# Turning the second token tile inside the first weight group, and the latents ahead of the memory, in a two-model transformer kernel

### What does this kernel compute?

```python
# first block, mixer
h = rms_norm(x, attn_norm_g)
proj = h @ w_in                                   # 1024 x 2496
c_q, c_kv, k_pe, rq, rk, rv, rg = split(proj)     # latents c_q (256), c_kv (128)
q  = rms_norm(c_q, mla_q_norm_g) @ mla_w_uq       # 256 x 768
kv = rms_norm(c_kv, mla_kv_norm_g) @ mla_w_ukv    # 128 x 1024
...
m  = rms_norm(mem, mem_norm_g)                    # memory, 256 x 1024
kv = m @ cross_w_kv                               # 1024 x 2048
...
# second block, in each of its two layers
x = x + mixer(rms_norm(x, mix_norm[layer]))
h = rms_norm(x, ffn_norm[layer])
x = x + (silu(h @ w_gate) * (h @ w_up)) @ w_down  # 1024 x 2816, twice, and 2816 x 1024
```

### Which lines change?

In the feed-forward stages the second tile's eight transposes are issued inside group 0, after the sixth of its eight k, behind a wait for every bank of D, rather than after the group. At the stage's start, TensorE waits for all D evictions but the last, unless the last job's bank is the one that group 0 fills. In the mixer the six latent transposes are issued before the memory's sixteen, and VectorE evicts the latents before the memory.

```diff
--- before.py
+++ after.py
@@ -736,15 +736,14 @@
             keep_running(pe, 9, width=P)
             rounded_linear(pe, "a", "w_in", "AD", [(0, 0), (0, 1), (1, 0), (1, 1)],
                            {(0, 1): lambda: norm_pe(pe, "a", tiles=(1,))})
-            if "B" in phases:
-                norm_pe(pe, "m", memx)
-
             for t in range(T):
                 pe.wait_ge(sem("cn"), 2 * (t + 1))
                 ps = fill(pe, "D", f"cT.{t}")
                 for k in range(3):
                     mm = nc.tensor.transpose(ps[:, k * P:(k + 1) * P], cn[:, t, k * P:(k + 1) * P], ident)
                 mm.then_inc(full["D"], 1)
+            if "B" in phases:
+                norm_pe(pe, "m", memx)
             await_moved(pe, "cT.1")
             uq, ukv = weights(pe, "w_uq", "uq.1.1"), weights(pe, "w_ukv", "ukv.1.1")
             for c, w_ in ((0, 512), (1, 256)):
@@ -1003,12 +1002,12 @@
                                                 ALU.mult).then_inc(sem("cn"), 1)
                         nc.vector.tensor_scalar(cn[:, t, QR:], proj[:, t, QR:QR + KVR], stat[:, 22 + t:23 + t], None,
                                                 ALU.mult).then_inc(sem("cn"), 1)
-            if "B" in phases:
-                norm_dve(dve, "m", "mem_norm_g", mT)
             for t in range(T):
                 ps = take(dve, "D", f"cT.{t}")
                 nc.vector.tensor_tensor(cT[:, :, t * P:(t + 1) * P], ps[:, 0:3 * P].rearrange("p (k n) -> p k n", k=3),
                                         bc(col("mla_q_norm_g", 3), P, 2), ALU.mult).then_inc(moved["D"], 1)
+            if "B" in phases:
+                norm_dve(dve, "m", "mem_norm_g", mT)
             for t in range(T):
                 nc.vector.tensor_copy(qk[:, t, 1, :, ND:], bc(proj[:, t, O["kpe"]:O["kpe"] + RD], H, 1)) \
                     .then_inc(sem("cn"), 1)
@@ -1892,7 +1891,7 @@
                 s_ = slice(piece * k, (piece + 1) * k)
                 split(h[:, s_], low_slot(j)[:, s_], low_slot(j, False)[:, s_], sem(f"cut_{u}"))
 
-            def gu3_pe(pe, i, middle):
+            def gu3_pe(pe, i, middle, at=KD // 2 - 1):
                 c, t = i // T, i % T
                 released[unit_at[f"{u}.gu.{c}"]] = f"{u}.gu.{T * c + T - 1}"
                 ps = fill(pe, "GU", f"{u}.gu.{i}")
@@ -1905,7 +1904,7 @@
                         pe.wait_ge(sem(f"cut_{u}"), cut_ready(j, kk // 2))
                     mm = three_passes(ps[:, :], (hTh[:, k, tok], hTl[:, k, tok]), (high_slot(j)[:, kk], low_slot(j)[:, kk]),
                                       k == 0, k == KD - 1)
-                    if k == KD // 2 - 1 and middle is not None:
+                    if k == at and middle is not None:
                         middle()
                 mm.then_inc(full["GU"], 1)
 
@@ -1932,15 +1931,24 @@
                                           c == 0 and k == 0, c == n - 1 and k == 1)
                 mm.then_inc(sem(f"down_{u}"), 1)
 
+            def second_tile(pe):
+                drained(pe, "D")
+                norm_pe(pe, u, tiles=(1,), ring="N")
+
             def f_pe(pe):
 
-                drained(pe, "D", "A")
+                last = filled["D"] - 1
+                if last % 4 == filled["GU"] % 2:
+                    drained(pe, "D")
+                else:
+                    pe.wait_ge(moved["D"], moves("D", last))
+                drained(pe, "A")
                 banks = fill(pe, "Y4", f"y_{u}")
                 for i in range(T * n + 1):
-                    if i == 1:
-                        norm_pe(pe, u, tiles=(1,), ring="N")
-                    if i < T * n:
-                        gu3_pe(pe, i, (lambda: tr3_pe(pe, i - 1)) if i else None)
+                    if i == 0:
+                        gu3_pe(pe, i, lambda: second_tile(pe), at=5)
+                    elif i < T * n:
+                        gu3_pe(pe, i, lambda: tr3_pe(pe, i - 1))
                     else:
                         tr3_pe(pe, i - 1)
                     if i:
```

### What did one profiled run look like?

The page is one execution under the profiler, slowest core; times in us unless marked ns, Lnnn a source line. Parts: engine busy times, 40 slices in busy tenths (PEclk is TensorE's granted clock), DMA queues, the critical chain, the costliest instruction groups (busy, mean ns, idle before and its releaser), DMA issues.

```text
span 1241.1 us, 20211 instructions
## 1 busy us (share of the span) xinstructions
PE 1135.4 (91%) x8575; PEld 861.6 (69%) x8575; DVE 750.5 (60%) x1209; ACT 302.0 (24%) x515; POOL 96.0 (8%) x88
## 2 busy tenths in 40 slices
PE   6999999999676779999999999899998889999998
PEld 5878847865333334996588888667878775788886
DVE  5678754442120115664788778677856457887785
ACT  5556234310010004333200000425345322000000
POOL 2011000000000000020000000000210541000000
PEclk9999999999897889999999999999899999999999
DMA  9650357189999998543855650334200428655600
GB/s 343 216 204 34 127 198 286 51 338 420 421 419 421 421 421 330 183 144 131 276 181 192 204 189 15 103 136 168 99 2 4 139 64 279 224 173 179 202 1 34
DMA packets 106944, 247.34 MB, mean 199 GB/s; under 512 B 7217, under 2 KB 61632, under 8 KB 94434
## 3 DMA queue, kind: packets, MB, share of 16 engines
q1 hardware_dynamic: 106660, 245.84, 54.3%
q0 software_dynamic: 144, 0.15, 0.1%
q10 hardware_dynamic: 46, 0.01, 0.0%
HBM read 244.93 MB, written 1.05 MB: 198 GB/s over the span
## 4 chain that ended last, share of the span: by engine, by line
PE 77%; DMA 10%; DVE 8%; SPq 2%; issue 2%; ACT 1%; POOL 0%; DVEq 0%
PE bank L502 16%; PE bank L504 16%; PE bank L503 16%; DMA arena<-expert_w_gate 6%; PE bank L360 5%; PE bank L1463 3%; PE bank L1478 2%; SPq L315 2%; PE bank L2605 2%; DMA const<-expert_w_gate 2%; PE bank L2586 1%; DMA arena<-cross_w_q 1%; DVE ring_w_rounded L548 1%; PE bank L2477 1%; PE bank L1916 1%
## 5 line engine op out<-in xcount | busy, mean ns | idle before, releaser
L502 PE MATMUL bank<-work_rounded,work_rounded 128*128 128x512 f32 (+2 forms) x792 | 311.1, 393 | 10.4 <-DVE work_rounded L1850 5.2
L504 PE MATMUL bank<-work_rounded,work_rounded 128*128 128x512 f32 (+2 forms) x792 | 305.4, 386 | 0.0
L503 PE MATMUL bank<-ring_w_rounded,work_rounded 128*128 128x512 f32 (+2 forms) x704 | 271.8, 386 | 0.0
L502 PEld LDWEIGHTS bank<-work_rounded,work_rounded 128*128 128x128 f32 x792 | 148.8, 188 | 40.1 <-issue 8.2
L504 PEld LDWEIGHTS bank<-work_rounded,work_rounded 128*128 128x128 f32 x792 | 148.7, 188 | 28.0
L503 PEld LDWEIGHTS bank<-ring_w_rounded,work_rounded 128*128 128x128 f32 x704 | 132.9, 189 | 23.7 <-issue 0.7
L1357 ACT ACTIVATE arena<-bank 128x256 f32<-128x256 f32 x52 | 20.0, 384 | 413.0 <-PE bank L504 336.6
L1463 PE MATMUL bank<-arena 128*32 128x256 f32 x864 | 69.1, 436 | 45.7 <-DMA arena<-expert_w_gate 29.3
L1850 DVE TENSOR_TENSOR ring_w_rounded<-arena,work_rounded 128x1024 fp32r<-128x1024 f32 x84 | 102.9, 1225 | 2.9
L1849 DVE CAST work_rounded<-arena 128x1024 fp32r<-128x1024 f32 (+1 forms) x140 | 93.8, 670 | 0.3
L1463 PEld LDWEIGHTS bank<-arena 128*32 128x32 f32 x864 | 36.4, 125 | 72.4 <-issue 59.0
(11 more groups left out here) (431 smaller groups left out, 1632.1 us busy)
## 6 DMA issues: line engine op xcount, KB each, us to landing
arena<-expert_w_gate SPq DMA_DIRECT2D x27, 1024.0 KB, 26.1
arena<-expert_w_up SPq DMA_DIRECT2D x27, 1024.0 KB, 23.5
arena<-expert_w_down SPq DMA_DIRECT2D x26, 1024.0 KB, 26.7
arena<-ffn_w_gate SPq DMA_DIRECT2D x22, 1024.0 KB, 5.5
arena<-ffn_w_up SPq DMA_DIRECT2D x22, 1024.0 KB, 8.1
arena<-ffn_w_down SPq DMA_DIRECT2D x22, 1024.0 KB, 5.2
arena<-hy_w_in SPq DMA_DIRECT2D x12, 856.0 KB, 7.1
arena<-w_in SPq DMA_DIRECT2D x8, 1024.0 KB, 13.6
```

Of the source, the lines that this page charges most:

```text
L502: nc.tensor.matmul(out, lhsT[0], rhs[0], start=first, stop=False)
L503: nc.tensor.matmul(out, lhsT[0], rhs[1], start=False, stop=False)
L504: return nc.tensor.matmul(out, lhsT[1], rhs[0], start=False, stop=last)
```

### What were the times without the change?

| | |
|---|---|
| time, median of 3 runs | 1242.4 us (1242.03 to 1242.45) |
| the profiled execution's own time | 1242.87 us |
| its span | 1241.1 us |
| granted TensorE clock, mean | 0.976 |
| TensorE (PE) busy | 1135.4 us, 91% |
| VectorE (DVE) busy | 750.5 us, 60% |
| chain that ended last, by engine | PE 77%, DMA 10%, DVE 8% |
| first feed-forward: group 0 starts | 606.65 us, after 0.78 us of waiting for the residual addition (L1119) |
| second feed-forward: group 0 starts | 1048.33 us in the chain, after 0.8 us of waiting for the addition (L2988) |
| a matmul of a feed-forward group | one per 0.23 us in the chain |
| TensorE's other waits in the two feed-forward stages | 1.6 and 1.0 us for L1850 in each, and 1.6 us for L437 at the end of the first |
| TensorE's waits from 60 to 170 us (mixer) | 1.5 us at L754, 1.6 us at L839 |

### What was predicted before the run?

TensorE was taken to carry the chain, waiting in three places for VectorE's freshly turned data. 1.5 + 1.5 + 1.7 = 4.7 us less, minus a little lost on the way, gave 1238.0 us, range 1236.4 to 1240.3.

### Did it help?

The edit hardly moved the run time (-0.32%).

The changed kernel took 1237.27 us (median of 8 runs, 1235.77 to 1240.09) against 1242.22 us for the kernel before beside it (8 runs): ratio 0.9968, 95% interval 0.9956 to 0.9979. Measured again on another occasion it was 1237.53 against 1242.01 us, ratio 0.9971 (0.9959 to 0.9982). The profiled execution took 1235.77 us, the fastest of the eight runs.

The account below looks back on a forecast made before the run.

Parts of the forecast that it names:

- a sum of three terms: Earlier TensorE starts in the two feed-forward stages and the mixer: 1.5 + 1.5 + 1.7 = 4.7 us.
- Mixer, forecast 1.7 us: Mixer: latents' evictions end near 73.0, TensorE's 22 transposes about 73.6, so the latents' products start 1.7 us earlier.
- later loads follow TensorE's releases: After the mixer: later loads are issued as TensorE releases, given beside the mixer's 1.7 us; no size of its own.
- First feed-forward stage, forecast 1.5 us: First feed-forward stage: transposes move from 612.24 to about 610.75; eviction, splits and group 1 follow, 1.5 us earlier.
- if group 0 begins up to 0.78 us earlier: Feed-forward start: in that case TensorE stands some 0.6 us at the transposes' new place until the scaled tile is there.
- Second stage, forecast 1.5 us: Second feed-forward stage: tile ready at 1052.34, transposes began at 1053.95, so 1.5 us gained again.
- The dropped wait is worth little by itself: Feed-forward start: dropping the wait for the last addition gains little; normalizing that addition's result sets when transposes can run.

### Why was the prediction right in sum, and what in it was off?

The kernel became faster because TensorE's next products come earlier in three places where they waited for VectorE's freshly turned data: in the mixer by 1.9 us, since the latents are turned and evicted ahead of the memory, and at the start of the two feed-forward stages by 1.35 and 1.50 us, since the second tile is transposed inside the first weight group (group 0, on the first tile) and so is ready sooner for group 1, which reads it. In the profiles these gains are handed on: the stretch from the mixer's transposes to the attention's is 1.91 us shorter, and the stretches that hold the two starts, up to the recurrent layer and up to the end, are 1.41 and 1.57 us shorter. Forecast were 4.7 us less by a sum of three terms and, with a little taken off, 1238.0 us. 1237.27 us was measured, 4.0 us less by the ratio (2.6 to 5.5; the medians are 4.95 us apart). In the trace the three places give 1.91 + 1.35 + 1.50 = 4.76 us.

- *Mixer, forecast 1.7 us, 1.91 measured.* The latents' products were held 1.51 us by evictions that stood behind the memory's. With the latents first, they were forecast to end near 73.0 and the products to start at about 73.6, bound by TensorE's own 22 transposes. They ended at 73.00 and started at 73.65. From the transposes to the attention's it took 34.85 us before and 32.94 us after, the same in every profile with this part. The products' block itself became 0.1 us shorter (5.43 to 5.33), which the forecast didn't count.
- *Whether the experts' stage, which waits for its weights, swallows that.* It doesn't: with the mixer's part alone the experts' last group came 394.4 us after the mixer's transposes, against 395.7 to 396.5 us with the old order. The prediction's reason, that later loads follow TensorE's releases, agrees with the trace: the first of the experts' weight transfers was issued 110.8 us after those transposes, against 112.7 us.
- *First feed-forward stage, forecast 1.5 us, 1.35 measured.* The forecast let the scaled second tile set when its transposes start. But TensorE still waits 0.78 us for the last residual addition at the stage's start, because that addition's bank is the one that the first weight group (group 0) fills, and so it reaches the transposes' new place 0.22 us after the tile was scaled. The prediction left this open ("if group 0 begins up to 0.78 us earlier") and counted the better case.
- *Second stage, forecast 1.5 us, 1.50 measured (1.44 against two other profiles).* Here the wait at the start is gone, and TensorE stands 0.78 us ahead of the transposes, where 0.6 was forecast, until the tile is scaled.
- *The dropped wait is worth little by itself: true only together with the other half.* With the full wait at the stage's start put back alone, group 1 of the second stage came 0.12 us later. With the wait dropped but the transposes behind group 0 again, group 1 came 1.05 to 1.11 us earlier than before the change; the prediction's "by itself" is wrong there: it is the new place of the transposes that takes the wait's worth away.
- *What the profile added.* It shows 7.2 us less, 2.3 more than the three stretches in which the change acts. 1.9 of this is in the recurrent layer, whose large products ran at a granted clock of 0.89 in one profile of the kernel before, of 1.00 in another and of 0.94 after the change. Two profiles alone would have credited the change with it.

What stays open is how much of the trace's gain the time keeps. The feed-forward part alone was timed 1.4 us under before (0.2 to 2.6), less than the 2.87 us that its profile shows at the two starts, and with the mixer's part alone (1.2 us, 0 to 2.4) it adds up to 2.6 us. Over the timed executions (the two kernels that ran only once left out) the mean granted clock was 0.9756 with the feed-forward part (32 executions, standard error 0.0003) and 0.9767 without (70, 0.0002). From the recurrent layer's large products to the next feed-forward stage five profiles with this part took 172.2, 172.1, 172.4, 172.7 and 175.6 us, three without it 174.1, 171.1 and 171.1 us; the large products themselves took 30.4 us in four of the five and 32.0 in one, against 32.03, 28.83 and 28.83 us. Whether the clock takes back about 1 us of the gain there (the means of the stretch are 173.0 and 172.1 us), or whether that is chance, these runs can't tell.

### What carries over to other kernels?

When two waits stand one behind the other on the same piece of data, shortening the first is worth only what the second leaves: here, in the second feed-forward stage, the residual addition's wait was worth 1.1 us while the normalized tile was used late, and 0.1 us once it was used as soon as it existed. Independent work (a group's last quarter of products) can stand between a turn (a transpose and its eviction) and the product that reads it, which was worth 1.35 and 1.50 us here, and of two turns that stand together the one whose reader comes next can go first, which was worth 1.9 us. Before a profile's difference is credited to a change, take it apart by stretches and leave out those that the change doesn't touch.

### What did the runs show of the hardware?

The granted clock of a stretch differs between executions of one kernel: the recurrent layer's large products took 32.03 us in one profile of the kernel before and 28.83 in another, and 30.4 us in both profiles of the changed kernel. What differs is how long products ran at the lower of the two levels (1.2 GHz, one of 512 columns per 0.43 us) before the clock rose to 2.4 GHz (one per 0.23 us). In the first profile of the kernel before they did so until 878.0 us, in the changed kernel's first until 871.7 us, and with the mixer's part alone none did. Ahead of them stand 32 products of 4 columns each, behind 8 of 512 columns, and all of this is busy time of TensorE, so the wait list shows nothing of it. The Trainium skill (TensorE: Matmul & The Clock Gate, Part 1: The HAM clock gate) says of the clock's rise at a kernel's start that the number of slow matmuls varies between runs of one kernel, with the phase that the gate is in. The different lengths here, in the middle of a kernel, look alike; no run here shows the gate's phase. The single executions of the kernel before are spread over 5.6 us (1238.85 to 1244.48 in 23 runs), more than the change's 4.0 us.

An idle time in the timeline can understate what a wait costs: behind the 0.78 us before group 0 the first product took 0.50 us of the chain, where one in the running stream adds 0.23, and dropping that wait alone brought group 1 forward by 1.05 to 1.11 us.
